# The samples' part of the residual update, on VectorE instead of GpSimd

**Profile.** One profiled execution on the slowest core, in us unless ns is written; L12 is line 12 of the kernel. 1 busy time (PEld: TensorE's weight loads), 2 busy tenths in 40 slices (PEclk: granted clock), 3 DMA queues, 4 the chain that ended last, 5 costly groups with the idle time before them and its releaser, 6 DMA issues.

```text
span 1506.7 us, 23953 instructions
## 1 busy us (share of the span) xinstructions
PE 1387.4 (92%) x10258; PEld 1278.5 (85%) x10258; DVE 713.6 (47%) x763; ACT 526.5 (35%) x592; POOL 107.8 (7%) x93
## 2 busy tenths in 40 slices
PE   4999999989889799999969999998998888999996
PEld 2899999869758699999959999996896678999996
DVE  1543443367773634444263433435578454444433
ACT  2433342334343432333243333323342443333421
POOL 0000000001710100000010000001026110000001
PEclk9999999989969899999989999999999799999998
DMA  9656574355404356554416666552752126444530
GB/s 352 252 191 221 187 254 160 135 211 205 159 1 132 140 196 224 189 198 150 151 66 219 200 208 220 210 198 86 266 184 97 35 98 208 147 148 139 192 115 35
DMA packets 50364, 255.30 MB, mean 169 GB/s; under 512 B 7022, under 2 KB 12014, under 8 KB 30062
## 3 DMA queue, kind: packets, MB, share of 16 engines
q1 hardware_dynamic: 45872, 249.51, 47.1%
q10 hardware_dynamic: 4238, 3.58, 0.8%
q0 software_dynamic: 176, 1.09, 0.2%
HBM read 249.26 MB, written 4.89 MB: 169 GB/s over the span
## 4 chain that ended last, share of the span: by engine, by line
PE 86%; DVE 7%; issue 2%; ACT 2%; DMA 1%; SPq 0%; DVEq 0%; ACTq 0%
PE PS L417 26%; PE PS L418 25%; PE PS L419 25%; PE PS L436 4%; DVE sq L1165 2%; DVE x L1173 1%; DMA z<-in_ada_w 1%; ACT y L882 1%; PE PS L630 1%; DMA x<-in_x 1%; PE PS L472 0%; PE PS L716 0%; DVE WLO L1094 0%; DVE sq L1130 0%; PE PS L663 0%
## 5 line engine op out<-in xcount | busy, mean ns | idle before, releaser
L417 PE MATMUL PS<-hmh,WHI 128*128 128x320 f32 x1856 | 587.1, 316 | 23.1 <-DVE hml L1152 23.0
L418 PE MATMUL PS<-hml,WHI 128*128 128x320 f32 x1856 | 579.5, 312 | 0.0
L419 PE MATMUL PS<-hmh,WLO 128*128 128x320 f32 x1856 | 579.2, 312 | 0.0
L1094 DVE TENSOR_TENSOR WLO<-raw,WHI 128x2048 fp32r<-128x2048 f32 (+1 forms) x148 | 365.8, 2472 | 416.4 <-ACT WHI L837 416.4
L837 ACT ACTIVATE WHI<-raw 128x2048 fp32r<-128x2048 f32 (+1 forms) x148 | 303.4, 2050 | 405.3 <-PE PS L419 405.1
L417 PEld LDWEIGHTS PS<-hmh,WHI 128*128 128x128 f32 x1856 | 353.4, 190 | 46.9 <-issue 45.1
L418 PEld LDWEIGHTS PS<-hml,WHI 128*128 128x128 f32 x1856 | 354.0, 191 | 0.2
L419 PEld LDWEIGHTS PS<-hmh,WLO 128*128 128x128 f32 x1856 | 353.6, 191 | 0.0
L417 PE MATMUL PS<-hh,WHI 128*128 128x320 f32 x704 | 218.4, 310 | 11.8 <-ACT y L882 11.8
L418 PE MATMUL PS<-hl,WHI 128*128 128x320 f32 x704 | 217.3, 309 | 0.0
L419 PE MATMUL PS<-hh,WLO 128*128 128x320 f32 x704 | 216.9, 308 | 0.0
(11 more groups left out here) (231 smaller groups left out, 892.4 us busy)
## 6 DMA issues: line engine op xcount, KB each, us to landing
raw<-in_w_in SPq DMA_DIRECT2D x88, 1024.0 KB, 4.8
ada<-in_ada_w SPq DMA_DIRECT2D x128, 512.0 KB, 4.6
raw<-in_w_out SPq DMA_DIRECT2D x32, 1408.0 KB, 6.0
raw<-in_m_in SPq DMA_DIRECT2D x20, 1024.0 KB, 4.8
raw<-in_m_out SPq DMA_DIRECT2D x8, 1024.0 KB, 4.7
z<-in_ada_w SPq DMA_DIRECT2D x4, 1024.0 KB, 11.8
big<-in_ada_w SPq DMA_DIRECT2D x2, 1024.0 KB, 16.4
x<-in_x SPq DMA_DIRECT2D x1, 1280.0 KB, 7.7
```

Source lines behind the costliest of these rows:

```text
L417: mm(out, hi, rhi, start=first, stop=False)
L418: mm(out, hi, rlo, start=False, stop=False)
L419: return mm(out, lo, rhi, start=False, stop=last)
L1094: tt(WLO[:, slot, 0:width], raw[:, slot, 0:width], WHI[:, slot, 0:width].bitcast(F32), ALU.subtract).then_inc(s_lo[slot], 1)
```

**Old kernel.**

| what | value |
|---|---|
| time, median of 3 runs | 1510.21 us (1508.94 to 1510.48) |
| profiled execution: own time, span | 1508.52 us, 1506.7 us |
| granted TensorE clock, mean | 0.955 of full speed |
| TensorE busy | 1387.4 us, 92% |
| VectorE busy | 713.6 us, 47% |
| ScalarE busy | 526.5 us, 35% |
| GpSimd busy | 107.8 us, 7% |
| last residual update, VectorE's first product to the end of its last addition | 1496.13 to 1503.82 us (7.69 us) |

**Computes.**

```python
def modulate(y, i):
    return rms_norm(y, g_pre[i]) * (1.0 + mod[:, i, 1]) + mod[:, i, 0]

def residual(y, out, i, w):
    return y + w * mod[:, i, 2] * rms_norm(out, g_post[i])

x = residual(x, swiglu(modulate(x, 0), f_in[0], f_out[0]), 0, FFN_RES_WEIGHT)
mix, ... = mixer(modulate(x, 1), ...)
x = residual(x, mix, 1, 1.0)
x = residual(x, swiglu(modulate(x, 2), f_in[1], f_out[1]), 2, FFN_RES_WEIGHT)
```

**Change tried.** VectorE does the product with rst2 and the addition to x for the samples (512 elements per partition each), the first ahead of the prompt's first product, the second behind it. GpSimd keeps the product of y and the gate, and `x_scaled`. Semaphores are signalled as before (`s_xs` now by VectorE); the two chain counts follow the number of marked instructions.

```diff
--- before.py
+++ after.py
@@ -82,8 +82,8 @@
 
 
 ACT_CHAIN = 7
-DVE_CHAIN = 45
-POOL_CHAIN = 13
+DVE_CHAIN = 48
+POOL_CHAIN = 10
 
 SUMMED = 5
 SEG = TP + 2 + NB * (TS + 2)
@@ -1165,7 +1165,12 @@
                     done[k] = ch.mark(stt(sq[:, k, 0:TP], y[:, k, 0:TP], mod[m][:, k, 0:1], rst2[:, 0:TP],
                                           ALU.mult, ALU.mult))
 
+                dve.wait_ge(s_pre, 2 * n + 2)
+                sampled = ch.mark(tt(pre[:], pre[:], rst2[:, TP:T].rearrange("p (b t) -> p b t", t=TS).unsqueeze(1)
+                                     .to_broadcast([P, KT, NB, TS]), ALU.mult))
                 term(0)
+                ch.wait(sampled)
+                tt(seq(x[:]), seq(x[:]), pre[:], ALU.add).then_inc(s_xs, 1)
                 for k in range(KT):
                     if k + 1 < KT:
                         term(k + 1)
@@ -1507,7 +1512,6 @@
             pool.wait_ge(s_xin, 16)
             pool.sem_inc(s_xs, 1)
             pool.sem_inc(s_x, KT)
-            rs2 = rst2[:, TP:T].rearrange("p (b t) -> p b t", t=TS).unsqueeze(1).to_broadcast([P, KT, NB, TS])
 
             def x_scaled(n, m):
 
@@ -1520,10 +1524,6 @@
                 pool.wait_ge(ev["gs"], n + 2)
                 pool.wait_ge(s_sqp, 4 * n + 5)
                 tt(pre[:], seq(y[:]), by_seq(mod[m], 0), ALU.mult).then_inc(s_pre, 1)
-                pool.wait_ge(s_pre, 2 * n + 2)
-                pool.wait_ge(s_pr, n + 1)
-                ch.link(tt(pre[:], pre[:], rs2, ALU.mult))
-                tt(seq(x[:]), seq(x[:]), pre[:], ALU.add).then_inc(s_xs, 1)
 
             def conv(l):
```

**Estimate beforehand.** VectorE's chain was taken to bound the six residual updates: 1.8 us of hold removed, 1.2 us of instructions added, 0.6 us less each; 1510.2 - 3.6 = 1506.6 us, 1504.5 to 1509.8 in 8 of 10 cases.

**Effect.** About level: a run takes 0.34% less time than it did.

| | kernel before | changed kernel |
|---|---|---|
| time, median of 9 runs | 1509.83 us (1508.94 to 1510.87) | 1504.98 us (1503.18 to 1506.47) |
| ratio | | 0.9966, 95% interval 0.9957 to 0.9975 |
| profiled execution, span | 1506.7 us | 1502.8 us |
| granted TensorE clock, mean | 0.955 | 0.955 |

The ratio is worth 5.1 us (3.8 to 6.5). The profile page of the changed kernel: the span, the busy times of the engines, and their busy tenths in forty slices.

The account below looks back on a forecast made before the run.

Parts of the forecast that it names:

- Nothing but the update's chain bounds the time there, so VectorE's length counts one for one: At the six residual updates TensorE has no weights product to run; VectorE's sixteen prompt instructions are the chain, 8.52 us at 299 us.
- VectorE's slow instructions are slow because GpSimd runs beside them: In the update at 299 us, GpSimd holds up VectorE's first three products and first addition on shared memory access, losing 2.6 us.
- The two moved instructions had held VectorE for 1.8 us per update: Of the 2.6 us lost in the update at 299 us, about 1.8 fall to the samples' product and addition on GpSimd.
- The pair on VectorE costs 1.2 us: In each update, two added VectorE instructions of 512 elements per partition advance the chain by 0.60 us each, 1.2 together.
- The scaling that stays on GpSimd still costs 0.8 us: In updates with GpSimd's scaling of x, it begins some 1.5 us earlier and still costs 0.8 us; its result is wanted far later.
- The sum, 3.6 us, 1506.6 us: Six residual updates, each 0.6 us shorter, the last one included, take 3.6 us off 1510.2 us, giving 1506.6 us.
- The rival, that the first products are slow by themselves and the time goes to 1517.4 us: In the updates, the added instructions come on top, 6 x 1.2 = 7.2 us, 1517.4 us; chance of slower 0.07.

**Why the prediction was right, and where it missed a size.**

The change took 5.1 us (ratio 0.9966, 0.9957 to 0.9975) from a kernel of 1509.8 us. The main cause is that GpSimd's product and addition for the samples had held up VectorE, whose instructions were the chain at the time, by 2.09 us in each of six residual updates, while the same two instructions on VectorE cost 1.21 us. Both figures are from the last update, in which GpSimd has nothing else to do: 8.02 us with the pair on GpSimd, 7.14 with it on VectorE, 5.93 with it left out. In the other five, leaving the pair out of both engines took 2.07 to 2.08 us off. The remainder, 0.88 us, or a little less where GpSimd's scaling of x then holds longer, makes 5.15 us over the six updates in the traces.

- *Nothing but the update's chain bounds the time there, so VectorE's length counts one for one.* Right. First VectorE instruction to last addition, summed over the six updates, went from 52.24 to 47.09 us, and the time fell by as much (5.15 and 5.1 us). Of VectorE's sixteen prompt instructions the first fifteen count, though, as the third step below shows.
- *VectorE's slow instructions are slow because GpSimd runs beside them.* Right. With the GpSimd pair moved, the prompt's first products were at 0.40 us on the chain. With a useless GpSimd product put back, which no instruction waits for, the first of them took 1.26 us of busy time instead of 0.48, and the time rose by 4.1 us. With a GpSimd fill of 0.52 us in its place, which reads nothing, the time did not rise (ratio to the kernel before 0.9968); the fill was over before VectorE's second instruction began, so what a long one does was not shown. With only the samples' product moved, 2.6 us of the 5.1 were gained. The Trainium skill (SBUF — State Buffer, Who interferes with whom) describes the port pair that the two engines share as an exclusive lock, kept for a whole instruction; the traces agree in that VectorE's second instruction waits for GpSimd's. It ends 0.27 to 0.30 us after GpSimd's profiled end, less than its own 0.48, so the two records overlap a little.
- *The two moved instructions had held VectorE for 1.8 us per update.* This is the term that was mis-sized: it was 2.09 us (1.91 - 0.88 for two products and 1.40 - 0.34 for an addition). The prediction took it as a remainder: it read 307.87 us as the end of the last addition and set the plain length of eight pairs, 5.92 us, against the 8.52 up to there. But the chain leaves VectorE at the end of the *seventh* addition, as ScalarE's square of that tile is what the first sum of squares waits for. The timeline of the kernel before shows the last two additions as one row that starts at 307.46 and runs on past that point:

```profile
307.46 0.74 DVE L1173 TENSOR_TENSOR x<-x,sq 128x256 f32<-128x256 f32 x2
...
308.40 1.09 DVE L1181 TENSOR_TENSOR sq<-sq 128x320 f32<-128x320 f32 x2 [0.20 <-ACT sq L863]
```

  Eight products and seven additions took 5.60 us undisturbed (the last update with the pair left out), so the loss was 2.92, not 2.6. Less the scaling's 0.82, that leaves 2.10 for the pair. The same slip was in the last update, where 7.69 us also end with the seventh addition.
- *The pair on VectorE costs 1.2 us.* Right: 1.21. The addition advances the chain by 0.60, as the row taken for it did. The product, now the first instruction after a wait, shows 0.69, but the prompt's first product is no longer first and gives back 0.08 of that (0.48 to 0.40).
- *The scaling that stays on GpSimd still costs 0.8 us.* Right: 0.88 in two updates (an addition at 1.22 us instead of 0.34) and 0.82 in the others. It starts 1.33 us earlier in the update than before (1.83 us after VectorE's first instruction, not 3.16), and nothing waits for its result in the update, as forecast.
- *The sum, 3.6 us, 1506.6 us.* The measured 1504.98 us lies inside the range of 1504.5 to 1509.8, near its fast end, and the gain is 1.4 times what was forecast. Put right, the sum reads 2.09 - 1.21 = 0.88 per update, 5.3 us in all.
- *The rival, that the first products are slow by themselves and the time goes to 1517.4 us.* It did not hold: once GpSimd was silent, the prompt's first product took 0.40 us of the chain, and the kernel without the pair on either engine ran its first two in 0.88 us in the last update, where the kernel before took 1.89.

**What to carry to other kernels.**

Here two elementwise engines were not two: while GpSimd ran an instruction that reads SBUF, VectorE's next instruction on two SBUF tiles was held for most of it. The two GpSimd instructions, of 1.51 and 1.32 us, held VectorE for 1.03 and 1.06 us, and VectorE did the same two pieces of work for 0.6 us each. Before work is given to GpSimd "beside" VectorE, look whether VectorE's instructions of the same form have two lengths in the trace, and whether the long ones coincide with GpSimd's; if VectorE is the chain there, count the hold as the price. When a loss is computed as a remainder, check which instruction of the row really ends the chain, and price the slow instructions one by one beside it.

**What the runs showed of the hardware.**

- What a GpSimd instruction costs VectorE depends on what VectorE had begun. GpSimd products that began 0.04 and 0.10 us after VectorE's first instruction ended 1.59 and 1.61 us after it (the useless product added to the changed kernel, and the samples' product of the kernel before); the loss was 0.79 us behind a VectorE instruction of 0.69 us, and 1.03 behind one of 0.48. Either is about 0.1 us less than what then remained of GpSimd's.
- Waiting for the other engine shows as busy time, on both: the samples' scaling on GpSimd took 1.08 us in the kernel before, and 1.18 to 1.53 in the changed one, where it began while VectorE was in the middle of an instruction. VectorE's busy time fell by 5.2 us with twelve instructions more, since waiting for GpSimd had been counted as busy.
- GpSimd's fill of the same 512 elements per partition took 0.52 us. Its product of two SBUF operands took 1.08 us at the least (the scaling in the kernel before), and 1.25 for the product of y and the gate, which began some 0.3 us before the end of a VectorE addition on two SBUF tiles.
